# First expert pass turned inside the layer's token stage, new PSUM banks and weight layout in a decoder step

**Profiler page.** One profiled execution on the slowest core, in us unless ns is written; L12 is line 12 of the kernel. 1 busy time (PEld: TensorE's weight loads), 2 busy tenths in 40 slices (PEclk: granted clock), 3 DMA queues, 4 the chain that ended last, 5 costly groups with the idle time before them and its releaser, 6 DMA issues.

```text
span 1316.1 us, 16005 instructions
## 1 busy us (share of the span) xinstructions
PE 1262.1 (96%) x6395; PEld 776.4 (59%) x6395; DVE 338.1 (26%) x1001; ACT 228.4 (17%) x550; POOL 103.4 (8%) x170
## 2 busy tenths in 40 slices
PE   7999999999989999999999999999998999999976
PEld 5777667778766667767677777444544443323322
DVE  2130001301076874223101102445411110202106
ACT  1000100000157874324100001001001010000002
POOL 1000001002040003030000000000300000000021
PEclk9999999999999999999999999999999999999998
DMA  9983233451222005653380300810569999999954
GB/s 264 125 152 68 86 123 106 121 117 56 98 74 64 1 1 178 178 154 103 114 228 0 128 1 0 297 75 17 176 199 358 325 323 366 377 358 396 398 223 168
DMA packets 127713, 217.13 MB, mean 165 GB/s; under 512 B 19360, under 2 KB 67424, under 8 KB 127477
## 3 DMA queue, kind: packets, MB, share of 16 engines
q1 hardware_dynamic: 113750, 179.78, 40.8%
q0 software_dynamic: 13888, 36.31, 10.9%
HBM read 192.28 MB, written 22.17 MB: 163 GB/s over the span
## 4 chain that ended last, share of the span: by engine, by line
PE 87%; DMA 4%; DVE 4%; issue 1%; ACT 1%; SPq 1%; POOL 0%; DVEq 0%; ACTq 0%; POOLq 0%
PE ps L1006 31%; PE ps L1454 11%; PE ps L633 10%; PE ps L1311 7%; PE ps L1463 6%; PE ps L1060 5%; PE ps L1141 3%; PE ps L1176 3%; PE ps L1152 3%; DMA arena<-expert_w_down_dram 1%; PE ps L1097 1%; PE ps L1246 1%; DMA arena<-c_neg_dram 1%; DMA arena<-c_pick_dram 1%; DMA arena<-x_d,arena 1%
## 5 line engine op out<-in xcount | busy, mean ns | idle before, releaser
L1006 PE MATMUL ps<-arena 128*128 128x288 f32 x1696 | 416.3, 408 | 1.1 <-DVE arena L2017 0.5
L1006 PEld LDWEIGHTS ps<-arena 128*128 128x128 f32 x1696 | 322.8, 191 | 92.0 <-issue 1.2
L1454 PE MATMUL ps<-arena 128*32 128x512 f32 (+2 forms) x896 | 169.0, 595 | 1.8 <-DVE arena L2301 1.8
L633 PE MATMUL ps<-arena 128*128 128x512 f32 (+3 forms) x456 | 151.0, 542 | 1.9 <-DVE arena L2263 1.7
L1454 PEld LDWEIGHTS ps<-arena 128*32 128x32 f32 (+2 forms) x896 | 58.7, 130 | 108.3 <-issue 108.3
L633 PEld LDWEIGHTS ps<-arena 128*128 128x128 f32 (+1 forms) x456 | 67.0, 172 | 81.7 <-issue 78.2
L1311 PE MATMUL ps<-arena 128*128 128x288 f32 x384 | 99.0, 408 | 0.0
L1463 PE MATMUL ps<-arena 128*32 128x512 f32 (+2 forms) x448 | 87.8, 613 | 3.5 <-DMA arena<-expert_w_down_dram 2.3
L1311 PEld LDWEIGHTS ps<-arena 128*128 128x128 f32 x384 | 70.5, 190 | 20.0 <-issue 2.8
L1060 PE MATMUL ps<-arena 128*128 128x384 f32 (+1 forms) x192 | 63.9, 494 | 0.0
L1463 PEld LDWEIGHTS ps<-arena 128*32 128x32 f32 (+2 forms) x448 | 29.7, 132 | 54.5 <-issue 51.4
(11 more groups left out here) (266 smaller groups left out, 852.4 us busy)
## 6 DMA issues: line engine op xcount, KB each, us to landing
arena<-expert_w_gate_dram SPq DMA_DIRECT2D x16, 2048.0 KB, 12.4
arena<-expert_w_up_dram SPq DMA_DIRECT2D x16, 2048.0 KB, 14.0
arena<-expert_w_down_dram SPq DMA_DIRECT2D x16, 2048.0 KB, 13.8
arena<-w_in_dram SPq DMA_DIRECT2D x7, 1536.0 KB, 7.6
arena<-w_in_dram SPq DMA_DIRECT2D x10, 1024.0 KB, 13.1
y_d<-arena POOLq DMA_DIRECT2D x12, 512.0 KB, 8.0
arena<-x_prompt_dram SPq DMA_DIRECT2D x8, 512.0 KB, 8.9
arena<-w_in_dram SPq DMA_DIRECT2D x2, 2048.0 KB, 33.4
```

Of the source, the lines that this page charges most:

```text
L633: return lambda k: nc.tensor.matmul(product_rows(n, i, h)[:, 0:w], lhs(k)[:, i * P:i * P + m], rhs(k, h), start=(k == 0), stop=(k == chunk ...
L1006: mm = nc.tensor.matmul(bank(n, b)[:, 0:HALF], lhs(k), rhs[:, k, b * HALF:(b + 1) * HALF], start=(k == 0), stop=(k == chunks - 1))
L1454: mm = nc.tensor.matmul(ps[rows, up_bank(p, j), :], xgT[p % 3][:, k, rows], matrix(r, j)[:, k, :], start=(k == 0), stop=(k == KC - 1))
```

**Starting point.**

- median time (3 runs): 1315.29 us (1315.14 to 1317.05)
- the profiled execution's own time: 1317.77 us
- its span in the trace: 1316.1 us
- TensorE (PE) busy: 1262.1 us, 96% of the span
- VectorE busy: 338.1 us, 26%
- ScalarE busy: 228.4 us, 17%
- HBM read: 192.28 MB
- share of the hardware DMA queue (16 engines): 40.8%
- mean granted TensorE clock: 0.989

**Task.**

```python
D_MODEL, N_EXPERTS, TOP_K, D_EXPERT, PLE_DIM = 1024, 16, 2, 512, 256
# per token, after the first layer norm
ple = sigmoid(x1 @ ple_w_gate) * (p @ ple_w_proj)
moe = sum(gate_e * ((silu(x1 @ w_gate[e]) * (x1 @ w_up[e])) @ w_down[e]) for e in top2)   # 16 experts
y   = layer_norm(alpha * x1 + moe + ple)
```

**Modification.** The rows of pass 0 are turned by a new task `xg_T` of the `later` list, ahead of the last `ple_proj`, and copied by ScalarE alone. The expert passes use other PSUM banks: turned rows in 2 and 3, gate and up products in 4 and 5, turned hidden rows in 6, down products in 7 and 0. The wait for all `later` results moves from ahead of the first pass to behind its gate product. Each weight matrix is loaded with consecutive rows per partition (one run of 16 KB where there were runs of 2 or 4 KB), and the transposes take columns with a stride of 8 (rows) or 4 elements (hidden rows) to match. Of the four experts with four blocks, two are placed first and two last, with four more small VectorE operations to work out the places, and the sets of passes become (0, 1), (2, 3, 4), (5, 6, 7), (8, 9), (10, 11). GpSimd issues the gathers in another order against its stores. Buffers in SBUF change places.

```diff
@@ -43,7 +43,7 @@
 PROMPT_CMP = (SEQ - CMP_BLOCK) // CMP_STRIDE + 1
 SAMPLE_CMP = (PAST + TNEW - CMP_BLOCK) // CMP_STRIDE + 1
 PARTS = [4] * 4 + [3] * 8 + [2] * 4
-OWNER = [r for r in range(N_EXP) for _ in range(PARTS[r])]
+OWNER = [r for r in [0, 1] + list(range(4, N_EXP)) + [2, 3] for _ in range(PARTS[r])]
 N_PASS = len(OWNER) // 4
 N_MORE = N_EXP * ((TOK - 32 * min(PARTS) + P - 1) // P)
 N_BLOCK = N_PASS + N_MORE
@@ -324,19 +324,21 @@
         t += [("ple_gate", i)]
         if i == TILE_ORDER[1]:
             t += [("rank", 0)]
+        if i == TILE_ORDER[-1]:
+            t += [("xg_T", 0)]
         t += [("ple_proj", i)]
     return t
 
 
 def later_by_act(kind, a):
-    return kind in ("gate", "ple_gate", "router", "affinity", "p_T") or (kind == "x1_T" and a[1] == 1)
+    return kind in ("gate", "ple_gate", "router", "affinity", "p_T", "xg_T") or (kind == "x1_T" and a[1] == 1)
 
 
 def pass_owners(p):
     return OWNER[4 * p:4 * p + 4]
 
 
-SETS = ((0, 1), (2, 3), (4, 5, 6), (7, 8, 9), (10, 11))
+SETS = ((0, 1), (2, 3, 4), (5, 6, 7), (8, 9), (10, 11))
 
 
 def weight_order():
@@ -359,7 +361,10 @@
 
 def up_bank(p, j):
 
-    return 2 + UP_ORDER.index((p, j)) % 2
+    return 4 + UP_ORDER.index((p, j)) % 2
+
+
+Y_BANKS = (7, 0)
 
 
 def bass_hybrid_decoder_step_kernel(nc, A, C, O):
@@ -496,11 +501,11 @@
 
 
         ring_w = [view(4096 * i, 4096) for i in range(WRING)]
-        xgT = [view(32768 + 1024 * i, KC, P) for i in range(3)]
+        xgT = [view(42112 + 1024 * i, KC, P) for i in range(3)]
         silu = [view(35840 + D_EXP * i, D_EXP) for i in range(3)]
         xg = [view(38016 + 1024 * i, D) for i in range(2)]
-        hT = [view(42112 + 512 * i, 4, P) for i in range(2)]
-        y_exp = [view(43136 + 1024 * i, D) for i in range(2)]
+        hT = [view(32768 + 512 * i, 4, P) for i in range(2)]
+        y_exp = [view(33792 + 1024 * i, D) for i in range(2)]
         picked = [[view(12288 + 2048 * i + 1024 * j, D) for j in range(2)] for i in range(NT)]
         gate_diag = view(45184, 2, NT, P)
 
@@ -975,7 +980,7 @@
                     was, j_was = WEIGHTS[n - WRING]
                     sp.wait_ge((gated_done, up_done, down_done)[j_was], LAST_PASS[was] + 1)
                 expert = sp.value_load(seats[0:1, r:r + 1], min_val=0, max_val=N_EXP - 1)
-                src = A[names[j]][0][bass.ds(expert, 1)].rearrange("o (k p) c -> p (o k) c", p=P)
+                src = A[names[j]][0][bass.ds(expert, 1)].rearrange("o (p k) c -> p (o k) c", p=P)
                 sp.dma_start(ring_w[n % WRING].rearrange("p (k c) -> p k c", k=src.shape[1]), src).then_inc(ew_in[n % WRING], 16)
 
 
...
@@ -1412,6 +1417,11 @@
                         later_emptied(pe, "p_T", a)
                     lhs, w, chunks = (x1T, ple_w, KC) if gate else (pT, ple_p, 2)
                     mm = two_halves(n, a, lambda k: lhs[:, k], lambda k, h: w[:, k, 512 * h:512 * h + 512], chunks)
+                elif kind == "xg_T":
+                    pe.wait_ge(xg_in[0], 16)
+                    columns = xg[0].rearrange("t (p k) -> t k p", k=KC)
+                    for k in range(KC):
+                        mm = nc.tensor.transpose(bank(n, k // 4)[:, k % 4 * P:(k % 4 + 1) * P], columns[:, k], ident)
                 elif kind == "rank":
 
                     pe.wait_ge(chosen, 1)
@@ -1424,12 +1434,10 @@
                 mm.then_inc(later_filled, 1)
 
 
-            pe.wait_ge(act_later, l_act)
-            pe.wait_ge(dve_later, l_dve)
-
             def turn_x(rows):
+                columns = rows.rearrange("t (p k) -> t k p", k=KC)
                 for k in range(KC):
-                    mm = nc.tensor.transpose(ps[:, k // 4, k % 4 * P:(k % 4 + 1) * P], rows[:, k * P:(k + 1) * P], ident)
+                    mm = nc.tensor.transpose(ps[:, 2 + k // 4, k % 4 * P:(k % 4 + 1) * P], columns[:, k], ident)
                 return mm
 
             def shares(p):
@@ -1460,34 +1468,34 @@
                     pe.wait_ge((act_y, dve_y)[h], p)
                     for k in range(4):
                         for r, rows in shares(p):
-                            mm = nc.tensor.matmul(ps[rows, 5 + h, :], hT[p % 2][:, k, rows],
+                            mm = nc.tensor.matmul(ps[rows, Y_BANKS[h], :], hT[p % 2][:, k, rows],
                                                   matrix(r, 2)[:, k, 512 * h:512 * h + 512], start=(k == 0), stop=(k == 3))
                     mm.then_inc((half_down, down_done)[h], 1)
 
...
             def turn_h(rows):
+                columns = rows.rearrange("t (p k) -> t k p", k=4)
                 for k in range(4):
-                    mm = nc.tensor.transpose(ps[:, 4, k * P:(k + 1) * P], rows[:, k * P:(k + 1) * P], ident)
+                    mm = nc.tensor.transpose(ps[:, 6, k * P:(k + 1) * P], columns[:, k], ident)
                 return mm
 
             def next_rows(p):
                 pe.wait_ge(xg_in[p % 2], 16 * (p // 2 + 1))
-                if p:
-                    pe.wait_ge(act_x, p)
-                    pe.wait_ge(dve_x, p)
+                pe.wait_ge(act_x, p)
+                pe.wait_ge(dve_x, p)
                 turn_x(xg[p % 2]).then_inc(x_turned, 1)
 
             def bank_read(p, j):
@@ -1499,8 +1507,12 @@
 
             def gated(p):
                 weights_ready(p, 0)
-                pe.wait_ge(act_x, p + 1)
-                pe.wait_ge(dve_x, p + 1)
+                if p:
+                    pe.wait_ge(act_x, p + 1)
+                    pe.wait_ge(dve_x, p + 1)
+                else:
+                    later_emptied(pe, "xg_T", 0)
+                    later_emptied(pe, "ple_proj", TILE_ORDER[-2])
                 bank_read(p, 0)
                 up_product(p, 0).then_inc(gated_done, 1)
 
@@ -1520,12 +1532,14 @@
                     pe.wait_ge(hT_ready, p)
                 turn_h(silu[p % 3]).then_inc(h_turned, 1)
 
-            next_rows(0)
+            pe.nop().then_inc(x_turned, 1)
             for few in SETS:
                 after = NEXT_SET[few]
                 for p in few:
                     gated(p)
                     if p == 0:
+                        pe.wait_ge(act_later, l_act)
+                        pe.wait_ge(dve_later, l_dve)
                         next_rows(1)
                 for p in few:
                     up(p)
@@ -1786,6 +1800,8 @@
                 elif kind == "p_T":
                     m = token_rows(a)
                     last = nc.scalar.copy(pT[:, :, a * P:a * P + m], bank(n, 0)[:, 0:2 * m].rearrange("p (k t) -> p k t", k=2))
+                elif kind == "xg_T":
+                    last = nc.scalar.copy(xgT[0].rearrange("p k t -> p (k t)"), pair(n).rearrange("p h c -> p (h c)"))
                 elif kind == "router":
                     last = nc.scalar.copy(halves(router_parts), pair(n)[:, :, 0:HALF])
                 elif kind == "affinity":
...
@@ -2220,6 +2236,10 @@
                 link(v.tensor_scalar(e_twelve, e_place, 12.0, 0.0, ALU.subtract, ALU.max))
                 link(v.tensor_tensor(e_base, e_four, e_twelve, ALU.add))
                 link(v.scalar_tensor_tensor(out=e_base, in0=e_place, scalar=4.0, in1=e_base, op0=ALU.mult, op1=ALU.subtract))
+                link(v.tensor_scalar(e_twelve, e_place, 4.0, -40.0, ALU.is_ge, ALU.mult))
+                link(v.tensor_scalar(e_four, e_place, 2.0, 32.0, ALU.is_ge, ALU.mult))
+                link(v.tensor_tensor(e_four, e_four, e_twelve, ALU.add))
+                link(v.tensor_tensor(e_base, e_base, e_four, ALU.add))
                 link(v.tensor_scalar(e_base, e_base, 32.0, None, ALU.mult))
                 link(v.tensor_scalar(e_room, e_place, 4.0, None, ALU.is_ge))
                 link(v.scalar_tensor_tensor(out=e_room, in0=e_place, scalar=12.0, in1=e_room, op0=ALU.is_ge, op1=ALU.add))
...
@@ -2323,7 +2343,7 @@
                     dve.wait_ge(down_done, p - 1)
                 take_hT(p % 2).then_inc(hT_ready, 1)
 
-            next_rows(0)
+            dve.engine_nop().then_inc(dve_x, 1)
             for few in SETS:
                 after = NEXT_SET[few]
                 if few == SETS[0]:
...
@@ -2491,16 +2511,26 @@
 
             gather(0)
             gather(1)
-            for p in (2, 3):
-                pool.wait_ge(x_turned, p - 1)
-                gather(p)
-            for p in range(N_PASS):
-                if p + 4 < N_PASS:
-                    pool.wait_ge(x_turned, p + 3)
-                    gather(p + 4)
-                pool.wait_ge(act_y, p + 1)
-                pool.wait_ge(dve_y, p + 1)
-                pool.dma_start(y_d[p * P:(p + 1) * P, :], y_exp[p % 2]).then_inc(y_stored[p % 2], 16)
+            pool.wait_ge(later_filled, lat["xg_T", 0] + 1)
+            gather(2)
+            pool.wait_ge(x_turned, 2)
+            gather(3)
+
+            def gather_behind(q):
+                if q + 2 < N_PASS:
+                    pool.wait_ge(x_turned, q + 1)
+                    gather(q + 2)
+
+            for few in SETS:
+                after = NEXT_SET[few]
```

(30 more changed lines are left out.)

**Forecast.** TensorE was taken to bound the kernel from 990.67 us on, nearly without a gap. 1315.3 us less 13.7 us from three gaps, plus 3 us of costs, gave 1304.6 us; predicted 1304.5 us, between 1299 and 1313.

**After the run.** Run time went down by 1.0%.

The changed kernel took 1303.85 us (median of 4 runs, 1302.47 to 1306.01) against 1316.17 us for the kernel before in the same comparison: a ratio of 0.9896, with a 95% interval from 0.9875 to 0.9918. The change made the kernel 1% faster, and the interval is clear of 1. The profiled execution of the changed kernel took 1302.99 us, with a span of 1301.3 us.

A forecast was written before the change was run, and what follows sets the result against it.

The forecast's parts named there:

- The gap at the start: Between last per-layer and first gate product: 3.7 us of 4.6 us gap won, plus 1.7 us of slow first product.
- The wait for gathered rows: A turn waited 3.3 us for rows gathered behind a GpSimd store; issuing the gather earlier saves 4.5 us with slow restart.
- The late weights at the end: Last set's down matrix came 2.3 us late, product behind took 8.65 for 7.10 us; two experts there save 3.8 us.
- Longer runs may help, but I allow 2 us of new waits.: Passes 2 to 9 want four matrices each with no slack; 2 us of new waits allowed, no gain counted for longer runs.
- The prediction's sum: 36 matrices of 2.1 MB plus 8 MB rows and stores: 84 MB, 210 us, for eight passes of some 22.4 us each.
- The strided transposes: Transposes in the expert passes may read slower with strides; eight take 0.87 us now, 1 us allowed in all.
- the strongest way to the other side: Strided reads double all 144 transposes, 0.11 us more each, 16 us, ending at about 1318 us; chance of slower 0.09.

**Why the prediction was right, and where a step of it failed.**

**The main cause.** The expert stage of the changed kernel is shorter by 12.5 us of 285.6 because TensorE, which bounds it, no longer stands still for the turn of the first pass, for gathered rows or for weights, and no longer runs at a lower clock behind those gaps (0.53 to 0.57 of full speed in the 3.4 to 4 us behind each, full speed in the changed kernel). Three parts of the change are needed. With the first turn put back behind the per-layer results the stage took 279.7 us for 273.1 us; with the gathers put back behind the stores 280.3 us; with the weights in runs of 2 and 4 KB again 279.7 us. Over all their runs these three kernels took 0.9957, 0.9965 and 0.9942 of the time before, the whole change 0.9896. The parts lean on each other, so these losses do not add up to 12.5 us. The fourth part, two of the fullest experts last and new sets of passes, does nothing that the runs show: without it the ratio was 0.9886, and with short runs it was 0.9935 without it and 0.9942 with it. The new PSUM banks and buffer places were in every changed kernel, so what they do by themselves stays open; the terms below add up to 5.55 + 4.9 + 2.9 - 1.1 = 12.3 us of the 12.5 us, which leaves little for them.

**The time.** Forecast were 1304.5 us, 10.8 us less than the 1315.29 us of the kernel before; measured were 1303.85 us, 12.3 us less than the 1316.17 us that it took in the comparison. So the gain was put 1.5 us too low. That it came so near is partly luck: one of the three gains came from a part of the change that the prediction gave no gain.

**The gap at the start** was put at 5.4 us (3.7 us of gap and 1.7 us of slow product). The traces of before and after give 4.56 + 1.88 - 0.89 = 5.55 us, and undoing the early turn cost 6.6 us of the stage. This step held.

**The wait for gathered rows** was put at 4.5 us, because a gather stood behind a store in GpSimd's queue. From the traces it was 3.3 us of waiting, 0.5 us in the turn behind it (1.57 us for 1.04) and 1.1 us in the down product behind that (8.22 us for 7.07), 4.9 us:

```profile
1147.13 1.57 PE L1432 MATMUL ps<-arena 128*128 128x128 f32 x8 [3.27 <-DMA arena<-x_d,arena]
1148.63 8.22 PE L1463 MATMUL ps<-arena 128*32 128x512 f32 x64
```

This step held, but its reach was not seen: beside long weight runs the same wait grows. With the old gathers in the changed kernel it was 4.6 us and the stage lost 7.2 us; with long runs alone in the kernel before it was 9.2 us, and that kernel took 1.0007 of the time before, no gain at all.

**The late weights at the end**, a down matrix that came 2.3 us late and the slow product behind it, were put at 3.8 us, "gone with two experts in the last set". The size was a little high, since the product in that place waits 0.9 us for VectorE once the weights are there: 2.28 + 1.55 - 0.91 = 2.9 us. The mechanism was wrong: the step that failed is that the order of the experts would take this wait away. With the four fullest experts first again, and so four experts in the last set, but with long runs, no product waited for a weight, and the stage was as short (272.8 us). With two experts in the last set and short runs the waits came back, at passes 8 and 9: 3.7 + 0.2 + 1.65 us and a product of 8.78 us for 7.09. What took the waits away is the rate: from 1100 to 1220 us, with the DMA full in both, 422 GB/s with runs of 16 KB against 398 GB/s with the short ones.

**"Longer runs may help, but I allow 2 us of new waits."** This step left out the cause of the last gain. The prediction's sum, 84 MB at 400 GB/s or 210 us for eight passes of 22.4 us (179 us), said that the rate was not enough once TensorE got no more pauses, and was then all but ignored. Its direction came true, not its size: without the long runs the stage lost 6.6 us, and with them no weight was waited for, though even 422 GB/s bring 84 MB only in 199 us. The sum leaves out that the ring of 8 slots lets SyncE load ahead: in the changed kernel the first of these 36 matrices was issued at 982.3 us, 50 us before the first product of pass 2, and the last of them was wanted at 1204.4 us, so there were some 222 us for them. Nor do all eight passes want four matrices each: passes 8 and 9, with two new experts each, want six, and that is where the waits came with short runs. Term by term the forecast missed by the 2 us of new waits that never came, less the 0.9 us too many at the end; the other terms were within 0.4 us.

**The strided transposes** were allowed 1 us, and that they would take twice as long, 16 us more, was named as the strongest way to the other side. Four transposes with a stride of 4 elements took 0.47 or 0.68 us for 0.44 or 0.59 us, eight with a stride of 8 took 0.90 us for 0.87 to 0.89 us: about 1.1 us over the stage, so the allowance was right and the rival did not come. What reads with the stride is the load of the rows into TensorE (PEld), and that did slow down, from 140 to 193 ns with a stride of 8 and from 141 to 211 ns with a stride of 4 (medians); with neighbouring columns put back it was 140 ns again. The loads of all transposes take some 8 us more by that, and most of it is hidden beside the matmuls. The turns of rows, before and after (ns, min/median/max):

```profile
L1432 PEld LDWEIGHTS ps<-arena x96: 137/140/231, 988.7 to 1208.8; 128*128 128x128 f32 x96
```

```profile
L1440 PEld LDWEIGHTS ps<-arena x88: 185/193/208, 991.1 to 1204.1; 128*128 128x128 f32 x88
```

The Trainium skill, "SBUF — State Buffer", section "Door 1: The DMA port swizzle", speaks of a penalty for every access that crosses to a new 16-byte line. The loads here step 16 and 32 bytes from one element to the next and agree with it, at 50 and 38% more; in the time of the transposes at most 15% is left of it.

**What to carry to other kernels.**

Where TensorE bounds a stage, price a gap as the gap plus the slow product behind it: 4.6 us of gap cost 1.9 us more here. When gaps are taken away, add up at once what the DMA must now bring in the shorter time; a rate that just kept up with a stage full of pauses can become the next wait. Count in that sum what is loaded ahead. Here making TensorE earlier, the runs longer and the gathers earlier each paid fully only beside the others: early turn and early gathers alone gave 0.9935, long runs alone 1.0007, all together 0.9896 of the time before. Long runs were no free gain: beside them a gather of 512 KB landed in a median of 10.3 to 11.3 us for 8.2 to 8.3 us, so it had to be issued earlier.

**What the runs showed of the hardware that was not expected.**

**Small transfers land later beside long runs.** From issue to landing the 12 gathers of 512 KB took, min, median and max, first in the kernel before, then with long runs alone:

```profile
DMA to landing us min/median/max: 6.3/8.3/10.5
```

```profile
DMA to landing us min/median/max: 4.3/10.5/16.9
```

In the three kernels with short runs the slowest gather took 10.0 to 10.6 us, in the five with long runs 16.8 to 17.5 us, whatever else they changed; the stores of 512 KB beside them went from medians of 7.1 to 8.0 us to 10.5 to 10.9 us. The Trainium skill, "DMA: Bandwidth & Descriptors", section "Queues, rings and completion order", says that each engine goes round its queues packet by packet. The landing times agree with the direction of it, since the packets of the loads are larger with long runs (50.59 MB in 4487 packets for 47.81 MB in 18607, all queues together); that this is the cause no row here shows.

**An issue can be held up with short runs.** In the kernel with short runs put back, SyncE's issue of one up matrix took a median of 3.05 us and up to 6.8 us; in the changed kernel 0.33 us (instruction and count, then min/median/max in ns):

```profile
L984 SPq DMA_DIRECT2D arena<-expert_w_up_dram x16: 372/3050/6810, 935.1 to 1216.9; - x16
```

```profile
L984 SPq DMA_DIRECT2D arena<-expert_w_up_dram x16: 332/333/333, 932.9 to 1196.1; - x16
```

In the kernel before, also with short runs, the median was 0.37 us and the longest 4.6 us; in the five kernels with long runs no issue of an up matrix took more than 0.35 us. The DMA was full in the first of these stretches, so this reads as a sign of the backlog and not a second cause; no run separates the two.

**The rate itself.** All DMA traffic of the one core ran at 419 to 434 GB/s in most full slices with 16 KB runs, a mean of 422 GB/s over 120 us against 398 GB/s with runs of 2 and 4 KB, 6% more. Nine tenths of it were weight loads (45.57 of 50.59 MB, or 380 GB/s, against 43.29 of 47.81 MB, or 361 GB/s); the rest were mostly gathers and stores. The Trainium skill, "DMA: Bandwidth & Descriptors", section "Measured (HBM→SBUF, 128 partitions, SWDGE, issued from GpSimd)", has 425 GB/s for a transfer of 16 MB. The loads here are of 2 MB and issued from SyncE, several in flight; with long runs and the other traffic counted in, the trace comes to nearly the same, 422 GB/s.
